# Prompt attention: a head pair's score maxima spread over eight groups, and three of its four transposes moved to the end of an earlier pair

## The chip, the cores and the metric

The kernel runs on one core of a Trainium2 chip. The metric is the device time of one execution, in microseconds (us); three executions are shown, and their median is the number that is compared. The profile comes from a further execution. TensorE (PE in the rows) does matrix products and transposes, VectorE (DVE) reductions and elementwise work, ScalarE (ACT) activations and copies out of PSUM, GpSimd (POOL) sums and fills, and SyncE (SP) only issues DMAs here. Each engine works through its own list of instructions in order; semaphores tie the lists together.

## What is computed

The whole kernel is one step of a two-layer encoder on 1024 prompt tokens and 8 running streams of 16 tokens. The change lies in the second layer's attention over the prompt alone: 16 heads of 64 dimensions, causal, with a decay between query and key that comes from a running sum of log forget values.

```python
s = jnp.einsum('bqhd,bkhd->bhqk', q, k).astype(jnp.float32) * (B_HD ** -0.5)
s = s + cum_q.transpose(0, 2, 1)[..., :, None] - cum_k.transpose(0, 2, 1)[..., None, :]
mask = q_pos[:, None] >= jnp.arange(k.shape[1])[None, :]
p = jax.nn.softmax(jnp.where(mask, s, -jnp.inf), axis=-1)
return jnp.einsum('bhqk,bkhd->bqhd', p.astype(v.dtype), v)
```

## The kernel before

The function is `fox_prompt`. It takes the heads in eight **pairs** `j` (two heads `e` of 64 rows fill the 128 partitions). For each pair four kinds of work are done ahead, while an earlier pair is still being worked on:

- `prep(j, n)`, n = 0 to 3: four transposes on TensorE turn half of the pair's K or Q (n = 0 K, 1 Q of tokens 0 to 511; n = 2 K, 3 Q of tokens 512 to 1023). ScalarE's `high` copies the result into `kx` or `qx` (two ACTIVATEs, L1825), VectorE's `low` puts the rounding rest into `ky` or `qy` (L1890).
- `maximum(j, e, n)`, 24 pieces a pair: approximate scores in one product, from which VectorE takes row maxima (`reduce_max`, L1898). The first piece of each head also waits for the semaphore `nc_loaded`, since a row pair of `kx` holds the negative running sum of the log forget values (`neg_cum_prompt`).
- `turn_max(j, e)`: the maxima of a head are turned, copied (`mrow`), and placed in `qx` by a small DMA.
- SyncE's DMAs: `load_kq` (K and Q of a pair into the one buffer `kq`, 512 KB each), `spread_halves` (four SBUF-to-SBUF copies of 256 KB), `load` (two small rows of `neg_cum_prompt` for `kx`, 8 KB in the two, and V, 512 KB), `place_max`. ScalarE's queue carries one more, `run_k` for the next stage (2048 KB), issued as pair 0 begins.

The pair itself then runs through 12 **groups**: two score products to a group, exponentials on ScalarE, sums on GpSimd, and after every second group the products with V (`weigh`). Scores run two groups ahead of `weigh`. The list `AHEAD_OF_GROUP` says which pieces of work for the next pair stand after the scores of group n, and every engine runs through the same list. The results of `prep`, `maximum`, `turn_max` and of the sums share three PSUM banks (`TURN = 3`, tile `fprompt_turn`) in the order of that list: `bank_free` waits until the piece three places earlier has been read.

Before the change the next pair's pieces stand so: group 0 has prep 0 and 1, group 1 has prep 2 and 3, groups 2 to 7 have four maxima each, turn_max follows in groups 6 and 8, groups 9 to 11 are empty. SyncE's list for pair j is

```python
load_kq(j + 1)       # waits until all four preps of pair j are turned
spread_halves(j)     # waits until ScalarE has copied all four
place_max(j, 0); place_max(j, 1)
load(j + 1)          # rows of neg_cum_prompt, and V
```

with line numbers 1604 and 1605 (K and Q), 1621 and 1622 (spread), 1626 (place_max), 1612 (rows of neg_cum_prompt) and 1615 (V).

Of the kernel before, what the change touches and what calls it, by code (L numbers as in the profile page):

```python
# [24 lines left out]
B_PAIRS = B_H // 2  # L25
# [133 lines left out]
def f32(ap):  # L159

    return ap.bitcast(fp32)
# [1351 lines left out]
def fox_prompt(nc, g, q_d, k_prompt, v_prompt, ncp_d, o_d, cache_k):  # L1513
    CPP = P
    SLOTS = 2
    QT = NP // 2
    BLOCKS = 2
    GROUPS = [(b, kt) for b in range(BLOCKS) for kt in range(QT * (b + 1))]
    NG = len(GROUPS)
# [4 lines left out]
    PREP = 4  # L1524
# [6 lines left out]

    PIECES = [(qt, a, min(a + CB, (qt + 1) * P)) for qt in range(NP) for a in range(0, (qt + 1) * P, CB)]
    NPC = len(PIECES)
    AHEAD_OF_GROUP = {0: [("prep", 0), ("prep", 1)], 1: [("prep", 2), ("prep", 3)]}
    for i in range(6):
        AHEAD_OF_GROUP[2 + i] = [("max", i // 3, 4 * (i % 3) + n) for n in range(4)]
    AHEAD_OF_GROUP[6] = AHEAD_OF_GROUP[6] + [("turn_max", 0)]
    AHEAD_OF_GROUP[8] = [("turn_max", 1)]
    SUMS_BATCH = {b + 1: u for b, u in UNIT_END.items()}

    def fillers(n):

        return AHEAD_OF_GROUP.get(n, [])


    shared = [(0, item) for n in range(NG) for item in fillers(n)]
    for j in range(B_PAIRS):
        for bt in range(BATCHES):
            if bt == 0 and j:
                shared.append((j - 1, ("sums", 1)))  # L1550
            if bt in SUMS_BATCH:
                shared.append((j, ("sums", SUMS_BATCH[bt])))
            if j + 1 < B_PAIRS:
                shared.extend((j + 1, item) for n in (2 * bt, 2 * bt + 1) for item in fillers(n))
    shared.append((B_PAIRS - 1, ("sums", 1)))
    order = {key: i for i, key in enumerate(shared)}

# [4 lines left out]
    with Scope(nc, "fprompt") as s:  # L1562
# [33 lines left out]
        with nc.Block() as block:  # L1596

            @block.sync
            def _(sp):
                def load_kq(j):  # L1600
                    cols = slice(j * CPP, (j + 1) * CPP)
                    if j:
                        wait(sp, turned, PREP * j)
                    sp.dma_start(kq[:, 0], kv[:, :, cols]).then_inc(k_loaded, 16)
                    sp.dma_start(kq[:, 1], qv[:, :, cols]).then_inc(q_loaded, 16)

                def load(j):
                    slot = j % SLOTS
                    if j >= SLOTS:
                        wait(sp, scores_ready, N * (j - 1))  # L1610
                    for e in range(2):
                        sp.dma_start(f32(kx[EXTRA_2[e], slot, e, :]), ncp_d[2 * j + e]).then_inc(nc_loaded, 16)
                    if j >= SLOTS:
                        wait(sp, weighed, BATCHES * (j - 1))
                    sp.dma_start(v[:, slot], vv[:, :, j * CPP:(j + 1) * CPP]).then_inc(v_loaded[slot], 16)

                def spread_halves(j):
                    slot = j % SLOTS
                    wait(sp, high_done, PREP * (j + 1))
                    for e in range(2):  # L1620
                        sp.dma_start(f32(ky[AWAY[e], slot, e, :]), f32(kx[HOME[e], slot, e, :])).then_inc(copied, 16)
                        sp.dma_start(f32(qy[HOME[e], slot, e, :]), f32(qx[HOME[e], slot, e, :])).then_inc(copied, 16)

                def place_max(j, e):
                    wait(sp, m_copied, 2 * j + e + 1)
                    sp.dma_start(f32(qx[EXTRA_1[e], j % SLOTS, e, :]).rearrange("l (t n) -> l t n", n=P), mrow[:, e, :]).then_inc(m_landed[e], 16)

                load_kq(0)
                wait(sp, zeroed, 2)
                load(0)  # L1630
                for j in range(B_PAIRS):
                    if j + 1 < B_PAIRS:
                        load_kq(j + 1)
                    spread_halves(j)
                    place_max(j, 0)
                    place_max(j, 1)
                    if j + 1 < B_PAIRS:
                        load(j + 1)

            @block.gpsimd  # L1640
            def _(pool):
# [46 lines left out]
            def _(pe):  # L1688
# [23 lines left out]
                def maximum(j, e, n):  # L1712
                    slot = j % SLOTS
                    qt, a, b = PIECES[n]
                    if n == 0:
                        pe.wait_ge(high_done, PREP * (j + 1))
                        pe.wait_ge(nc_loaded, 32 * (j + 1))
                        pe.wait_ge(zeroed, 2 if j < SLOTS else 2 * j)
                        pe.wait_ge(made, 3)
                        pe.wait_ge(ones_made, 2)  # L1720
                    bank_free(j, ("max", e, n))
                    to = bank(j, ("max", e, n))
                    last = b == (qt + 1) * P
                    ins = pe.matmul(to[:, 0:b - a], qx[:, slot, e, qt * P:(qt + 1) * P], kx[:, slot, e, a:b], start=True, stop=not last)
                    if last:
                        ins = pe.matmul(to[:, b - a - P:b - a], ident_r[:, :], mask_q[:, :], start=False, stop=True)
                    ins.then_inc(max_ready, 1)
# [50 lines left out]
                        ins = pe.transpose(ot[:, m, :], os[:, unit % 2, m * P:(m + 1) * P], g.ident[:, :])  # L1778
                    ins.then_inc(o_turned, 1)

                def fill(j, n):
                    for item in fillers(n):
                        if item[0] == "prep":
                            prep(j, item[1])
                        elif item[0] == "max":
                            maximum(j, item[1], item[2])
                        else:
                            turn_max(j, item[1])
# [5 lines left out]
                        scores(j + 1, n - N)  # L1794

                ones = g.one
                for n in range(NG):
                    fill(0, n)
                for n in range(4):
                    scores(0, n)  # L1800
                for j in range(B_PAIRS):
                    for bt in range(BATCHES):
                        for half in range(2):
                            ahead(j, 4 * bt + 4 + 2 * half)
                            ahead(j, 4 * bt + 5 + 2 * half)
                            if half == 0:
                                if bt == 0 and j:
                                    turn_out(j - 1, 1)
                                if bt in SUMS_BATCH:
                                    turn_out(j, SUMS_BATCH[bt])  # L1810
                            if j + 1 < B_PAIRS:
                                fill(j + 1, 2 * bt + half)
                        weigh(j, bt)
                turn_out(B_PAIRS - 1, 1)

# [1 line left out]
            def _(act):  # L1817
# [29 lines left out]
                        act.wait_ge(o_turned, unit - 1)  # L1847
                    act.activation(os[:, unit % 2, :], po[unit % 2][:, :], ACT.Copy).then_inc(o_copied, 1)

                def fill(j, n):  # L1850
                    for item in fillers(n):
                        if item[0] == "prep":
                            high(j, item[1])
                        elif item[0] == "turn_max":
                            copy_max(j, item[1])
# [4 lines left out]
                    elif j + 1 < B_PAIRS:  # L1860
                        exponential(j + 1, n - N)

                for n in range(NG):
                    fill(0, n)
                for n in range(4):
                    exponential(0, n)
                act.dma_start(g.run_k[:, :, :], cache_k[0].rearrange("(t p) h d -> p t (h d)", p=P)).then_inc(g.run_k_loaded, 16)
                for j in range(B_PAIRS):
                    for bt in range(BATCHES):
                        for half in range(2):  # L1870
                            ahead(j, 4 * bt + 4 + 2 * half)
                            ahead(j, 4 * bt + 5 + 2 * half)
                            if half == 0:
                                if bt == 0 and j:
                                    copy_out(j - 1, 1)
                                if bt in SUMS_BATCH:
                                    copy_out(j, SUMS_BATCH[bt])
                            if j + 1 < B_PAIRS:
                                fill(j + 1, 2 * bt + half)
                copy_out(B_PAIRS - 1, 1)  # L1880

            @block.vector
            def _(dve):
# [53 lines left out]
                    dve.wait_ge(cum_ready, 7 + 2 * i)  # L1937
                    dve.tensor_tensor(g.cum_hl[2 * B_H:3 * B_H, i, :], g.ncd[:, i, :], f32(g.cum_hl[0:B_H, i, :]), ALU.subtract).then_inc(cum_ready, 1)

                def fill(j, n):  # L1940
                    for item in fillers(n):
                        if item[0] == "prep":
                            low(j, item[1])
                        elif item[0] == "max":
                            reduce_max(j, item[1], item[2])
                            if item[2] == NPC - 1:
                                negate(j, item[1])
# [3 lines left out]
                dve.tensor_copy(mask_k[:, :], g.mask_kq[:, 0, :]).then_inc(made, 1)  # L1951
                dve.memset(mx[:, :, :, :], MX).then_inc(made, 1)
                dve.wait_ge(made, 4)
                for n in range(NG):
                    fill(0, n)
                for j in range(B_PAIRS):
                    for bt in range(BATCHES):
                        for half in range(2):
                            if half == 0:
                                if bt == 0 and j:  # L1960
                                    scale_out(j - 1, 1)
                                if bt in SUMS_BATCH:
                                    scale_out(j, SUMS_BATCH[bt])
                            if j + 1 < B_PAIRS:
                                fill(j + 1, 2 * bt + half)
                    if j == 0:
                        select_heads()
                    split_cumulative(j)
# [388 lines left out]
```

## Time and profile before

| | us |
|---|---|
| median of three executions | 3707.41 |
| lowest, highest | 3703.96, 3712.02 |
| the profiled execution, its own time | 3702.33 |
| its span in the trace | 3700.9 |
| of that: prompt attention, all eight pairs from the first scores on | 306 |

The profiled execution's own time is 1.4 us above its span. All times of events below count from the start of the span. Prompt attention's preparation begins at about 2195 us and its first scores at 2226 us; its last outputs are written before 2543 us. One pair takes about 39.6 us there. Engines are barred from the next stage until this one has ended, so time in it adds to the kernel's time.

### The profile page before, as it was taken

How to read it: one execution, taken by the hardware profiler on the slowest of the kernel's cores; microseconds unless marked ns; L12 is line 12 of the kernel's file. 1: busy time of each engine (PE TensorE's matmuls, PEld its weight loads, DVE VectorE, ACT ScalarE, POOL GpSimd, SP SyncE). 2: the span in 40 equal slices, each digit the busy share in tenths (PEclk: the TensorE clock that was granted, in tenths of full speed). 3: DMA queues.
4: the chain of work that ended last, by engine and by line, in shares of the span. 5: the costliest groups of instructions: out<-in, count | busy, mean ns of one | idle time of the engine just before them, and what ended most of it. 6: DMA issues, size and time to landing. Idle time of an engine off the chain costs nothing. (4 is left out here: it accounts for less than half of the span.)

```text
span 3700.9 us, 44090 instructions
## 1 busy us (share of the span) xinstructions
PE 3307.5 (89%) x17420; PEld 2844.9 (77%) x17420; DVE 1265.9 (34%) x1953; ACT 630.6 (17%) x1255; POOL 1207.5 (33%) x690
## 2 busy tenths in 40 slices
PE   7996696579999999997989948887868999999999
PEld 6885574468999999986867836665556899999998
DVE  3001333733323332336216155552333422332233
ACT  3111121211000000002112114443311100000000
POOL 5330121532333234304323115563042233323430
PEclk9998556789999999998989969998878999999999
DMA  4220312411111111102212123324641111111111
GB/s 148 89 84 30 80 63 56 156 43 35 57 45 34 34 51 45 40 1 86 86 64 88 63 60 93 92 64 147 232 151 40 35 57 45 34 34 55 46 36 52
DMA packets 177300, 254.41 MB, mean 69 GB/s; under 512 B 33684, under 2 KB 114840, under 8 KB 177160
## 3 DMA queue, kind: packets, MB, share of 16 engines
q1 hardware_dynamic: 140808, 183.45, 16.0%
q10 hardware_dynamic: 34448, 64.01, 4.9%
q0 software_dynamic: 1920, 5.24, 0.5%
q8 instruction: 85, 1.39, 0.2%
q14 instruction: 39, 0.32, 0.0%
HBM read 194.23 MB, written 50.44 MB: 66 GB/s over the span
## 5 line engine op out<-in xcount | busy, mean ns | idle before, releaser
L799 DVE TENSOR_TENSOR g_x<-ffn_y,g_x 128x512 f32<-128x512 f32 x396 | 273.9, 692 | 419.4 <-PE ffn_y L726 419.4
L791 DVE TENSOR_TENSOR ffn_hid<-ffn_up,ffn_hid 128x384 f32<-128x384 f32 x132 | 73.6, 558 | 706.3 <-PE ffn_up L705 706.3
L724 PE MATMUL ffn_y<-ffn_down_h,ffn_hid_h 128*128 128x512 f32 x792 | 308.2, 389 | 4.2 <-issue 4.2
L726 PE MATMUL ffn_y<-ffn_down_h,ffn_hid_l 128*128 128x512 f32 x792 | 308.5, 390 | 0.0
L725 PE MATMUL ffn_y<-ffn_down_l,ffn_hid_h 128*128 128x512 f32 x792 | 308.5, 389 | 0.0
L61 POOL TENSOR_TENSOR ffn_down_h<-ffn_raw_a,g_one 128x2048 fp32r<-128x2048 f32 x22 | 80.2, 3647 | 646.9 <-PE ffn_y L726 646.9
L760 ACT ACTIVATE ffn_hid_h<-ffn_hid 128x384 fp32r<-128x384 f32 x132 | 69.5, 527 | 996.7 <-DVE ffn_hid L791 996.7
L61 POOL TENSOR_TENSOR ffn_gate_h<-ffn_raw_a,g_one 128x1024 fp32r<-128x1024 f32 x44 | 88.7, 2015 | 330.1 <-DMA ffn_raw_a<-in_w_gu_dram 247.5
L703 PE MATMUL ffn_gate<-A_xth,ffn_gate_h 128*128 128x384 f32 x528 | 178.1, 337 | 7.1 <-DVE A_xtl L328 7.1
L703 PE MATMUL ffn_gate<-B_xth,ffn_gate_h 128*128 128x384 f32 x528 | 177.9, 337 | 6.9 <-DVE B_xtl L328 6.9
L1654 POOL TENSOR_TENSOR fprompt_acc<-fprompt_acc,fprompt_prob 128x512 f32<-128x512 f32 (+3 forms) x160 | 151.6, 948 | 90.5 <-ACT fprompt_prob L1841 75.0
L490 PE MATMUL w_in_y<-w_in_wh,A_xth 128*128 128x512 f32 x432 | 170.4, 394 | 8.3 <-POOL w_in_wl L447 8.3
L705 PE MATMUL ffn_gate<-A_xtl,ffn_gate_h 128*128 128x384 f32 x528 | 177.1, 336 | 0.0
L705 PE MATMUL ffn_gate<-B_xtl,ffn_gate_h 128*128 128x384 f32 x528 | 177.1, 335 | 0.0
L704 PE MATMUL ffn_gate<-B_xth,ffn_gate_l 128*128 128x384 f32 x528 | 177.1, 335 | 0.0
L704 PE MATMUL ffn_gate<-A_xth,ffn_gate_l 128*128 128x384 f32 x528 | 177.1, 335 | 0.0
L705 PE MATMUL ffn_up<-B_xtl,ffn_up_h 128*128 128x384 f32 x528 | 176.5, 334 | 0.0
L705 PE MATMUL ffn_up<-A_xtl,ffn_up_h 128*128 128x384 f32 x528 | 176.5, 334 | 0.0
L703 PE MATMUL ffn_up<-A_xth,ffn_up_h 128*128 128x384 f32 x528 | 176.5, 334 | 0.0
L703 PE MATMUL ffn_up<-B_xth,ffn_up_h 128*128 128x384 f32 x528 | 176.5, 334 | 0.0
L704 PE MATMUL ffn_up<-A_xth,ffn_up_l 128*128 128x384 f32 x528 | 176.4, 334 | 0.0
L704 PE MATMUL ffn_up<-B_xth,ffn_up_l 128*128 128x384 f32 x528 | 176.4, 334 | 0.0
(462 smaller groups left out, 7762.1 us busy)
## 6 DMA issues: line engine op xcount, KB each, us to landing
ffn_raw_b<-in_w_gu_dram SPq DMA_DIRECT2D x22, 1024.0 KB
ffn_raw_a<-in_w_down_dram SPq DMA_DIRECT2D x22, 1024.0 KB
ffn_raw_a<-in_w_gu_dram SPq DMA_DIRECT2D x20, 1024.0 KB, 5.2
frun_v<-in_cache_v_dram SPq DMA_DIRECT2D x8, 2048.0 KB, 10.0
B_run_k<-in_cache_k_dram SPq DMA_DIRECT2D x7, 2048.0 KB
qkvo<-w_in_stage ACTq DMA_DIRECT2D x54, 256.0 KB, 2.0
w_in_raw<-in_w_in_a_dram SPq DMA_DIRECT2D x24, 512.0 KB, 3.6
out_dram<-w_kvf_stage ACTq DMA_DIRECT2D x36, 256.0 KB, 2.0
```

Source lines behind the costliest of these rows:

```text
L61: return pool.tensor_tensor(out, in_, ones, ALU.mult)
L490: pe.matmul(psum[bank][:, :], xth[:, k, xs], wh[:, par, k], start=(k == 0), stop=False)
L703: pe.matmul(banks[j][:, :], h[:, f, k], xth[:, k, thirds[j]], start=(k == 0), stop=False)
L704: pe.matmul(banks[j][:, :], l[:, f, k], xth[:, k, thirds[j]], start=False, stop=False)
L705: ins = pe.matmul(banks[j][:, :], h[:, f, k], xtl[:, k, thirds[j]], start=False, stop=(k == KC - 1))
L724: pe.matmul(yp[c][:, :], hh[:, f, ts], dh[:, f, cs], start=(f == 0), stop=False)
L725: pe.matmul(yp[c][:, :], hh[:, f, ts], dl[:, f, cs], start=False, stop=False)
L726: ins = pe.matmul(yp[c][:, :], hl[:, f, ts], dh[:, f, cs], start=False, stop=(f == FG - 1))
L760: act.activation(hh[:, f, thirds[j]], hid[:, thirds[j]], ACT.Copy).then_inc(hid_high, 1)
L791: dve.tensor_tensor(hid[:, thirds[j]], up[j][:, :], hid[:, thirds[j]], ALU.mult).then_inc(prod_done, 1)
L799: dve.tensor_tensor(xs, yp[c][:, :], xs, ALU.add).then_inc(added, 1)
L1654: pool.tensor_tensor(to, to, new, ALU.add).then_inc(summed, 1)
```

## The change

The maxima of the next pair are spread over groups 0 to 7, with 2, 3, 3, 3, 3, 3, 3 and 4 to a group. Group 0 of pair j holds prep 3 of pair j+1 ahead of its two maxima; preps 0, 1 and 2 of pair j+2 stand in groups 9, 10 and 11. Maxima of queries 0 to 511 wait only for preps 0 and 1. In SyncE's list, `load` moves from behind `place_max` of the pair before to a place between `spread_halves` and `place_max` of its own pair; pair 0's stays at the start.

```diff
-    AHEAD_OF_GROUP = {0: [("prep", 0), ("prep", 1)], 1: [("prep", 2), ("prep", 3)]}
-    for i in range(6):
-        AHEAD_OF_GROUP[2 + i] = [("max", i // 3, 4 * (i % 3) + n) for n in range(4)]
...
+    FIRST_PARTS = PREP - 1
+    MAXIMA = [(e, n) for e in range(2) for n in range(NPC)]
+    AHEAD_OF_GROUP = {0: [(1, ("prep", FIRST_PARTS))]}
+    taken = 0
+    for n, count in enumerate((2, 3, 3, 3, 3, 3, 3, 4)):
+        AHEAD_OF_GROUP.setdefault(n, []).extend((1, ("max", e, i)) for e, i in MAXIMA[taken:taken + count])
+        taken += count
+    AHEAD_OF_GROUP[6].append((1, ("turn_max", 0)))
+    AHEAD_OF_GROUP[8] = [(1, ("turn_max", 1))]
+    for n in range(FIRST_PARTS):
+        AHEAD_OF_GROUP[NG - FIRST_PARTS + n] = [(2, ("prep", n))]
...
                     spread_halves(j)
+                    if j:
+                        load(j)
                     place_max(j, 0)
                     place_max(j, 1)
-                    if j + 1 < B_PAIRS:
-                        load(j + 1)
...
                 def maximum(j, e, n):
                     slot = j % SLOTS
                     qt, a, b = PIECES[n]
+                    pe.wait_ge(high_done, PREP * j + (2 if qt < QT else PREP))
                     if n == 0:
-                        pe.wait_ge(high_done, PREP * (j + 1))
                         pe.wait_ge(nc_loaded, 32 * (j + 1))
...
-                for n in range(NG):
-                    fill(0, n)
+                fill(BEFORE)
                 for n in range(4):
                     scores(0, n)
+                fill(START)
```

`BEFORE` is all of pair 0's work and `START` is preps 0 to 2 of pair 1; ScalarE and VectorE have the same lists. The order on the engines follows. TensorE, the beginning of a middle pair's group 0, before (`fprompt_turn` are the three banks; rows with `fprompt_kq` are preps, rows L1724 maxima; sums and the turned outputs of the pair that has just ended stand first):

```order
L1772 MATMUL fprompt_turn<-g_one,fprompt_acc 128x1 x8
L1778 MATMUL fprompt_o_turn<-g_ident,fprompt_os 128x128 x4
L1709 MATMUL fprompt_turn<-g_ident,fprompt_kq 128x128 x8
L1746 MATMUL fprompt_scores<-fprompt_qx,fprompt_kx 128x128
L1747 MATMUL fprompt_scores<-fprompt_qy,fprompt_ky 128x128
...
L1709 MATMUL fprompt_turn<-g_ident,fprompt_kq 128x128 x8
L1762 MATMUL fprompt_o_psum<-fprompt_prob,fprompt_v 64x512 x2
...
L1724 MATMUL fprompt_turn<-fprompt_kx,fprompt_qx 128x128
L1726 MATMUL fprompt_turn<-fprompt_mask_q,fprompt_ident_r 128x128
```

The same place of the changed kernel (its lines 1718 and 1733 are the ones that were 1709 and 1724):

```order
L1781 MATMUL fprompt_turn<-g_one,fprompt_acc 128x1 x8
L1787 MATMUL fprompt_o_turn<-g_ident,fprompt_os 128x128 x4
L1718 MATMUL fprompt_turn<-g_ident,fprompt_kq 128x128 x4
L1733 MATMUL fprompt_turn<-fprompt_kx,fprompt_qx 128x128
L1735 MATMUL fprompt_turn<-fprompt_mask_q,fprompt_ident_r 128x128
L1733 MATMUL fprompt_turn<-fprompt_kx,fprompt_qx 128x256
L1735 MATMUL fprompt_turn<-fprompt_mask_q,fprompt_ident_r 128x128
L1755 MATMUL fprompt_scores<-fprompt_qx,fprompt_kx 128x128
```

Two preps of four transposes stood between the turned outputs and the scores, and two more after those; now one prep stands there, and the pair's first maximum is the very next instruction. SyncE's list around one pair, before:

```order
L1604 DMA fprompt_kq<-out_dram 128x8x128
L1605 DMA fprompt_kq<-fox_q 128x8x128
L1621 DMA fprompt_ky<-fprompt_kx 64x1024
L1622 DMA fprompt_qy<-fprompt_qx 64x1024
L1621 DMA fprompt_ky<-fprompt_kx 64x1024
L1622 DMA fprompt_qy<-fprompt_qx 64x1024
L1626 DMA fprompt_qx<-fprompt_mrow 2x8x128 x2
L1612 DMA fprompt_kx<-neg_cum_prompt 2x1024 x2
L1615 DMA fprompt_v<-out_dram 128x8x128
```

and of the changed kernel (1613, 1614 load K and Q, 1630 and 1631 spread, 1621 and 1624 are `load`, 1635 is `place_max`):

```order
L1613 DMA fprompt_kq<-out_dram 128x8x128
L1614 DMA fprompt_kq<-fox_q 128x8x128
L1630 DMA fprompt_ky<-fprompt_kx 64x1024
L1631 DMA fprompt_qy<-fprompt_qx 64x1024
L1630 DMA fprompt_ky<-fprompt_kx 64x1024
L1631 DMA fprompt_qy<-fprompt_qx 64x1024
L1621 DMA fprompt_kx<-neg_cum_prompt 2x1024 x2
L1624 DMA fprompt_v<-out_dram 128x8x128
L1635 DMA fprompt_qx<-fprompt_mrow 2x8x128 x2
```

The rows of `neg_cum_prompt` stood in the cycle of the pair before their own, at its end; they now stand in their own pair's cycle, behind K, Q and the four copies.

## Rows read from the trace of the kernel before

**Rows 1.** Busy time by stretch: the pairs of prompt attention, granted clock as PEclk

```profile
core 0: us, PE busy (x) PEld busy (x) DVE busy (x) ACT busy (x) POOL busy (x), PEclk, DMA share, GB/s
2226.00:2532.00 306.00, 275.48 (x1603) 192.37 (x1602) 161.87 (x318) 133.27 (x279) 186.97 (x208) 0.97 0.30 77
```

**Rows 2.** Waits of TensorE, 2226 to 2532: total us, times, longest

```profile
PE fprompt_turn L1724 <- DVE fprompt_mx L1898: 13.0, 26, 1.3
PE fprompt_turn L1709 <- DVE fprompt_ky L1890: 9.0, 7, 1.3
PE fprompt_turn L1724 <- DVE fprompt_o L1919: 2.6, 7, 0.4
PE fprompt_turn L1724 <- DVE fprompt_qy L1890: 2.5, 7, 0.4
```

**Rows 3.** Timeline of TensorE in pair 2: start, duration, instruction, [idle before]

```profile
2315.56 0.63 PE L1709 MATMUL fprompt_turn<-g_ident,fprompt_kq 128*128 128x128 f32 x4 [1.29 <-DVE fprompt_ky L1890]
...
2318.80 0.22 PE L1724 MATMUL fprompt_turn<-fprompt_kx,fprompt_qx 128*128 128x128 f32 x1
...
2322.62 0.39 PE L1724 MATMUL fprompt_turn<-fprompt_kx,fprompt_qx 128*128 128x256 f32 x1 [0.33 <-DVE fprompt_mx L1898]
```

**Rows 4.** Timeline of SyncE's queue at the same time

```profile
2304.42 0.73 SPq L1612 DMA_DIRECT2D fprompt_kx<-neg_cum_prompt  x2
...
2316.22 0.40 SPq L1604 DMA_DIRECT2D fprompt_kq<-out_dram  x1
...
2318.00 0.60 SPq L1621 DMA_DIRECT2D fprompt_ky<-fprompt_kx  x1
...
2321.80 0.60 SPq L1622 DMA_DIRECT2D fprompt_qy<-fprompt_qx  x1
```

**Rows 5.** The fourth copy alone (L1622, issued at 2321.80): time to landing

```profile
DMA to landing us min/median/max: 6.8/6.8/6.8
```

**Rows 6.** The first copy alone (L1621, issued at 2318.00): time to landing

```profile
DMA to landing us min/median/max: 5.9/5.9/5.9
```

**Rows 7.** The last pair's prep 3, first and fourth copy, from two timelines

```profile
2473.71 0.63 PE L1709 MATMUL fprompt_turn<-g_ident,fprompt_kq 128*128 128x128 f32 x4 [1.29 <-DVE fprompt_ky L1890]
...
2476.15 0.54 SPq L1621 DMA_DIRECT2D fprompt_ky<-fprompt_kx  x1
...
2478.04 1.23 SPq L1622 DMA_DIRECT2D fprompt_qy<-fprompt_qx  x1
```

**Rows 8.** The last pair's first copy (L1621, issued at 2476.15)

```profile
DMA to landing us min/median/max: 3.0/3.0/3.0
```

**Rows 9.** The last pair's fourth copy (L1622, issued at 2478.04)

```profile
DMA to landing us min/median/max: 5.7/5.7/5.7
```

**Rows 10.** A small DMA (8 KB in two) on an empty queue, and its reader

```profile
2226.39 0.64 SPq L1626 DMA_DIRECT2D fprompt_qx<-fprompt_mrow  x1
...
2228.47 0.77 PE L1746 MATMUL fprompt_scores<-fprompt_qx,fprompt_kx 128*128 128x512 f32 x1 [1.38 <-DMA fprompt_qx<-fprompt_mrow]
```

**Rows 11.** Busy time and granted clock by stretch (columns of Rows 1)

```profile
2316.20:2328.60 12.40, 11.25 (x67) 8.00 (x67) 8.47 (x17) 5.48 (x10) 7.57 (x8) 1.00 0.76 186
...
1666.40:1670.20 3.80, 0.00 (x0) 0.00 (x0) 1.29 (x2) 0.09 (x1) 0.00 (x0) 0.51 0.89 346
1670.20:1676.70 6.50, 4.73 (x19) 4.12 (x20) 5.89 (x9) 4.02 (x9) 6.40 (x3) 0.50 0.09 17
...
2328.60:2332.00 3.40, 3.40 (x11) 2.92 (x12) 2.42 (x7) 1.19 (x2) 0.88 (x2) 0.50 0.33 96
...
2509.50:2512.90 3.40, 3.40 (x15) 2.46 (x16) 0.90 (x2) 0.56 (x2) 1.64 (x3) 0.50 0.00 0
```

**Rows 12.** Timeline of ScalarE: the two copies of one prep

```profile
2236.37 1.19 ACT L1825 ACTIVATE fprompt_kx<-fprompt_turn 64x512 fp32r<-64x512 f32 x2
```

**Rows 13.** DMA from 2226 to 2532: rate in 40 slices, a DMA of ScalarE's queue

```profile
GB/s 95 360 167 2 2 36 97 215 70 3 3 77 255 81 1 6 69 220 127 1 3 71 180 163 0 6 70 128 201 18 3 72 34 107 67 1 3 0 69 4
...
B_run_k<-in_cache_k_dram ACTq DMA_DIRECT2D x1, 2048.0 KB
```

More of the change, by code:

```diff
@@ L1533, in fox_prompt, with fillers @@
     NPC = len(PIECES)
-    AHEAD_OF_GROUP = {0: [("prep", 0), ("prep", 1)], 1: [("prep", 2), ("prep", 3)]}
-    for i in range(6):
-        AHEAD_OF_GROUP[2 + i] = [("max", i // 3, 4 * (i % 3) + n) for n in range(4)]
-    AHEAD_OF_GROUP[6] = AHEAD_OF_GROUP[6] + [("turn_max", 0)]
-    AHEAD_OF_GROUP[8] = [("turn_max", 1)]
-    SUMS_BATCH = {b + 1: u for b, u in UNIT_END.items()}
-    def fillers(n):
-        return AHEAD_OF_GROUP.get(n, [])
-    shared = [(0, item) for n in range(NG) for item in fillers(n)]
+    FIRST_PARTS = PREP - 1
[9 more added lines that the diff above has]
+        AHEAD_OF_GROUP[NG - FIRST_PARTS + n] = [(2, ("prep", n))]
+    SUMS_BATCH = {b + 1: u for b, u in UNIT_END.items()}
+    def fillers(j, n):
+        return [(j + dj, item) for dj, item in AHEAD_OF_GROUP.get(n, []) if j + dj < B_PAIRS]
+    BEFORE = ([(0, ("prep", n)) for n in range(PREP)] + [(0, ("max", e, n)) for e, n in MAXIMA]
+              + [(0, ("turn_max", e)) for e in range(2)])
+    START = [(1, ("prep", n)) for n in range(FIRST_PARTS)]
+    shared = BEFORE + START
     for j in range(B_PAIRS):
@@ L1552, in fox_prompt @@
                 shared.append((j, ("sums", SUMS_BATCH[bt])))
-            if j + 1 < B_PAIRS:
-                shared.extend((j + 1, item) for n in (2 * bt, 2 * bt + 1) for item in fillers(n))
+            for n in (2 * bt, 2 * bt + 1):
+                shared.extend(fillers(j, n))
     shared.append((B_PAIRS - 1, ("sums", 1)))
@@ L1634, in _ @@
                     spread_halves(j)
+                    if j:
+                        load(j)
                     place_max(j, 0)
                     place_max(j, 1)
-                    if j + 1 < B_PAIRS:
-                        load(j + 1)
             @block.gpsimd
@@ L1779, in turn_out, with fill @@
                     ins.then_inc(o_turned, 1)
-                def fill(j, n):
-                    for item in fillers(n):
+                def fill(items):
+                    for j, item in items:
                         if item[0] == "prep":
@@ L1810, in _ @@
                                     turn_out(j, SUMS_BATCH[bt])
-                            if j + 1 < B_PAIRS:
-                                fill(j + 1, 2 * bt + half)
+                            fill(fillers(j, 2 * bt + half))
                         weigh(j, bt)
@@ L1848, in copy_out, with fill @@
                     act.activation(os[:, unit % 2, :], po[unit % 2][:, :], ACT.Copy).then_inc(o_copied, 1)
-                def fill(j, n):
-                    for item in fillers(n):
+                def fill(items):
+                    for j, item in items:
                         if item[0] == "prep":
@@ L1861, in ahead @@
                         exponential(j + 1, n - N)
-                for n in range(NG):
-                    fill(0, n)
+                fill(BEFORE)
                 for n in range(4):
                     exponential(0, n)
+                fill(START)
                 act.dma_start(g.run_k[:, :, :], cache_k[0].rearrange("(t p) h d -> p t (h d)", p=P)).then_inc(g.run_k_loaded, 16)
@@ L1877, in _ @@
                                     copy_out(j, SUMS_BATCH[bt])
-                            if j + 1 < B_PAIRS:
-                                fill(j + 1, 2 * bt + half)
+                            fill(fillers(j, 2 * bt + half))
                 copy_out(B_PAIRS - 1, 1)
@@ L1938, in split_cumulative, with fill @@
                     dve.tensor_tensor(g.cum_hl[2 * B_H:3 * B_H, i, :], g.ncd[:, i, :], f32(g.cum_hl[0:B_H, i, :]), ALU.subtract).then_inc(cum_ready, 1)
-                def fill(j, n):
-                    for item in fillers(n):
+                def fill(items):
+                    for j, item in items:
                         if item[0] == "prep":
@@ L1953, in _ @@
                 dve.wait_ge(made, 4)
-                for n in range(NG):
-                    fill(0, n)
+                fill(BEFORE)
+                fill(START)
                 for j in range(B_PAIRS):
@@ L1963, in _ @@
                                     scale_out(j, SUMS_BATCH[bt])
-                            if j + 1 < B_PAIRS:
-                                fill(j + 1, 2 * bt + half)
+                            fill(fillers(j, 2 * bt + half))
                     if j == 0:
```

## The prediction, made before the changed kernel was run

> **What bounds the kernel now.** I looked at busy time by stretch first, then at TensorE's waits, then at the timelines of TensorE and SyncE around one pair, and last at the landings of single DMAs. Prompt attention's pairs last 306 us, and TensorE is busy for 275.5 of them [rows 1], with the other engines well below. TensorE works through its list in order, so this stage gets shorter only where TensorE waits less, and longer by whatever makes it wait more; a barrier ends the stage, so nothing of it is covered by the next one. TensorE's waits are few [rows 2]: 13.0 us in 26 places for VectorE's row maxima (four maxima share three banks, so the fourth waits until the first has been read, 0.33 us in [rows 3]), 9.0 us in seven places for `low` ahead of the fourth prep (1.29 us each, again the three banks), 2.5 us for `low` ahead of a pair's third maximum, and 2.6 us for outputs.
>
> **The change part by part.**
>
> *What it removes.* With three maxima to a group each finds its bank read, and a single prep in group 0 no longer has three others ahead of it. So 13.0 + 9.0 + 2.5 = 24.5 us can go [rows 2]. Group 7 keeps four maxima, seven times 0.33 us = 2.3 us; the 2.6 us for outputs stay, since the sums still stand in front of maxima in group 4. I take -22, and bounds of -24.5 and -15 (as the waits partly come back in another group).
>
> *What it moves on TensorE and ScalarE.* The transposes and maxima are the same in number, so TensorE's busy time is unchanged. ScalarE gets the copies of three preps, 1.2 us each [rows 12], in groups 9 to 11, between exponentials for which TensorE waits; over the stage ScalarE is busy for 133 of 306 us [rows 1], and the score products run two groups ahead. Between 0 and 1 us a pair: 0 to 7 us, I take +2, near the end with slack.
>
> *What it adds: a wait for the rows of `neg_cum_prompt`.* This is the term that decides. The first maximum of a pair waits until these rows have landed. Before, they were issued at 2304.42 [rows 4], and the maximum that reads them ran at 2318.80 [rows 3], 14 us later: fully covered. Now two things happen at once. The maximum stands directly behind prep 3 on TensorE, with no instruction between. And SyncE issues the rows only in the pair's own cycle, behind `load_kq`, which itself waits until prep 3 is turned, and behind the four copies, which wait for ScalarE's copy of prep 3. So nothing of that chain can start before TensorE is already at the waiting maximum, and everything that TensorE has left stands behind that maximum: scores, `weigh`, the other maxima. ScalarE, VectorE and GpSimd run dry behind it.
>
> The length of the chain can be read off, because it already runs in this order; it is merely covered now. In pair 2, prep 3 ends at 2315.56 + 0.63 = 2316.19 [rows 3]; K is issued at 2316.22, the first copy at 2318.00, and the fourth copy is issued from 2321.80 to 2322.40 [rows 4]. While it runs, TensorE works for 11.25 of 12.40 us [rows 11]; this cover is what the new order takes away. The rows then take two more issues. Lower bound: if they pass all that is queued, they land as a small DMA on an empty queue does, 2228.47 - 2226.39 = 2.1 us after its issue [rows 10]; with half of the 0.73 us of the two issues [rows 4] that is 2322.40 + 0.36 + 2.1 = 2324.9, or 8.6 us after prep 3. Upper bound: they come behind the last byte of the fourth copy, 2321.80 + 6.8 = 2328.6 [rows 4, 5], 12.4 us after prep 3. The queue is seen to hold up what is behind K and Q: the same first copy lands after 5.9 us behind them [rows 6] and after 3.0 us in the last pair, which has no K and Q ahead [rows 8]. So I lean to the upper end, though two small rows need not meet the slowest of the 16 engines: 11.0 us for each of the six pairs with a K and Q load. In the last pair prep 3 ends at 2474.34 and the fourth copy is issued until 2479.27 [rows 7] and lands at 2478.04 + 5.7 = 2483.7 [rows 9]: between 7.4 and 9.4 us, I take 8.5. In sum 6 x 11.0 + 8.5 = 74.5 us (59 to 84).
>
> A rule of the Trainium skill speaks for the lower end: DMA: Bandwidth & Descriptors, Queues, rings and completion order, says that completion does not follow the order of issue over all engines, so that a later small DMA on few engines can finish while an earlier one still runs on the others. By it alone the sum of this term would be nearer to 59 than to 84. The 5.9 against 3.0 us agree with its other half, that each engine takes its descriptors in order.
>
> *The first pair.* Its preps 0 to 2 now stand together at the start, so ScalarE has six copies and two exponentials ahead of the copy of prep 3, some 3 us more before the spread can be issued (1.2 us to a prep [rows 12]). And `run_k`, 2048 KB, is issued after these copies instead of before them; at the 360 GB/s seen [rows 13] it takes about 6 us on the same DMA engines. I take +5, between 0 and 10.
>
> *The clock.* Where TensorE idled between two stages (1666.4 to 1670.2, no busy time), the granted clock had fallen to half (1.2 instead of 2.4 GHz) and stayed there for 6.5 us after work began again; inside this stage half-clock stretches last 3.4 us [rows 11]. A stall of 8 to 12 us should cost one of them: 3.4 to 6.5 us of work at half speed, 1.7 to 3.25 us lost, seven times 12 to 23 us. Three such stretches of 3.4 us are in the stage already (the first and the last are shown), 5 us lost, which partly go. I take +13 (7 to 23).
>
> *Sum:* 74.5 + 5 + 13 - 22 + 2 = +72.5 us, with all bounds together +41 to +109. On the profiled execution's own 3702.3 us (span 3700.9) that gives 3774.8. The median of the runs shown is 5.1 us above that execution, so I predict 3780 for a median, 2.0% slower.
>
> **The rivals.** Differences of 0.2%, 7 us, are about what a measurement of this kernel can tell from none.
>
> 1. *The rows overtake the queue.* The 59 us apply, the first pair costs 2, the clock 11: +52, 3760. For it: the rows are two short pieces that use few engines. Against it: the 5.9 against 3.0 us [rows 6, 8]. The page named above belongs here. 15%.
> 2. *The rows come last and the clock stays down.* 84 us, 20 for the clock, 8 for the first pair, 4 on ScalarE: +94, 3801. For it: the 6.8 us of the fourth copy [rows 5] and the 6.5 us stretch [rows 11]. Against it: those engines that are done early. 15%.
> 3. *Faster: the rows are there in time, and only the removed waits count.* -22 + 2 = -20, 3687. It needs the rows within (22 - 2) / 7 = 2.9 us of prep 3's end. The place is the first maximum of each pair. Against it stands that SyncE's issues alone take 6.2 us after prep 3 [rows 3, 4], and that prep 3 is what they wait for; only another order of issue than the list's could do it. 3%.
> 4. *No change*, as the wait happens to be about as long as what is won, 2.9 us: excluded by the same rows but for an error in reading. 2%.
>
> **How the numbers follow.** The forecast (a wait of 10 to 12 us at seven places, 3768 to 3792) has 65%; rivals 1 and 2 have 15% each and are slower too; 3 has 3%, 4 has 2%. Slower is thus 95%, same 2%, faster 3%. The range runs from 3752, below rival 1, to 3806, above rival 2, and leaves out the two others and the far ends of the bounds.
>
> **What would show it.** In the changed profile TensorE's waits must have a new line at the head: the first maximum of a pair (L1733) waiting for the DMA of `neg_cum_prompt` into `fprompt_kx`, seven times, 8 to 13 us each, some 75 us in all. The waits for `fprompt_mx` and `fprompt_ky` should be near zero. PEclk should read 0.50 after each of the seven stalls, and the stage should take about 378 us instead of 306. SyncE's timeline should show L1621 behind the fourth copy, with TensorE idle meanwhile. The prediction is wrong if the rows land within 3 us, if TensorE has work ahead of that maximum that I did not see, or if the stage outside these stalls loses or gains more than 20 us.

## The result, and the profile after

The changed kernel took 3773.97 us (median of 4 runs, 3756.95 to 3778.81), the kernel before, beside it, 3708.51 us (median of 4, 3703.96 to 3712.02). The ratio of the means is 1.0169, with a 95% interval of 1.0135 to 1.0203: slower by 1.7%. The forecast was 3780 us, with a range of 3752 to 3806.

The profiled execution took 3772.88 us, 70.55 us more than the one of before. From its page, the span and the line of TensorE:

```profile
span 3771.4 us, 44266 instructions
...
PE 3323.5 (88%) x17420; PEld 2861.1 (76%) x17420; DVE 1267.6 (34%) x1953; ACT 629.0 (17%) x1255; POOL 1208.8 (32%) x690
```

The first view is the stage. From here on it runs from the first scores to the last turned output, which in the kernel before is this stretch (columns of [rows 1]):

```profile
2225.80:2537.10 311.30, 278.31 (x1623) 194.77 (x1622) 162.08 (x319) 133.87 (x280) 189.08 (x211) 0.97 0.29 76
```

and in the changed kernel, with the stall of pair 1 and the two stretches behind it below:

```profile
2227.70:2612.20 384.50, 294.32 (x1622) 209.30 (x1622) 167.13 (x319) 131.71 (x279) 189.06 (x211) 0.82 0.25 61
2289.80:2301.20 11.40, 0.00 (x1) 0.04 (x1) 7.59 (x11) 1.18 (x2) 0.05 (x1) 0.51 0.94 213
2301.20:2307.10 5.90, 5.90 (x21) 4.13 (x23) 2.56 (x5) 0.55 (x2) 0.91 (x2) 0.50 0.15 37
2307.10:2312.00 4.90, 4.90 (x31) 3.37 (x27) 2.45 (x6) 2.17 (x4) 2.38 (x3) 1.00 0.00 0
```

The stage is 73.2 us longer; the rest of the span is 2.7 us shorter. Of the 73.2 us, 16.0 are TensorE's busy time (294.32 against 278.31), and 57.2 its idle time (90.2 against 33.0). The same matmuls are busy for longer because the clock is at 1.2 GHz more of the time: 2 x (1 - 0.82) x 384.5 gives about 138 us at half clock, before about 19. Some 71 of the 138 us lie in the seven stalls themselves, where TensorE has nothing that they could slow down. TensorE's waits in this stage, as in [rows 2]:

```profile
PE fprompt_turn L1733 <- issue: 65.4, 6, 11.8
PE fprompt_turn L1733 <- DMA fprompt_kx<-neg_cum_prompt: 15.0, 1, 15.0
PE fprompt_turn L1733 <- DVE fprompt_o L1926: 3.3, 7, 0.8
PE fprompt_turn L1781 <- POOL fprompt_acc L1663: 2.5, 1, 2.5
PE fprompt_turn L1733 <- DVE fprompt_mx L1905: 2.5, 7, 0.4
```

Seven new stalls stand at the head, 80.4 us in all. The wait for `fprompt_mx` fell from 13.0 to 2.5 us; those for `fprompt_ky` (9.0) and `fprompt_qy` (2.5) are gone. Only one stall names the DMA of `neg_cum_prompt`; six are put down to "issue", time for which the trace shows no releaser. That they have the same cause has to come from timelines and experiments. TensorE's and SyncE's timelines in pair 1, which answer to [rows 3] and [rows 4]:

```profile
2289.17 0.60 PE L1718 MATMUL fprompt_turn<-g_ident,fprompt_kq 128*128 128x128 f32 x4
2301.20 0.45 PE L1733 MATMUL fprompt_turn<-fprompt_kx,fprompt_qx 128*128 128x128 f32 x1 [11.43 <-issue]
```

```profile
2289.80 0.40 SPq L1613 DMA_DIRECT2D fprompt_kq<-out_dram  x1
2290.24 0.57 SPq L1614 DMA_DIRECT2D fprompt_kq<-fox_q  x1
2291.02 1.18 SPq L1630 DMA_DIRECT2D fprompt_ky<-fprompt_kx  x1
...
2294.36 1.47 SPq L1631 DMA_DIRECT2D fprompt_qy<-fprompt_qx  x1
2295.88 1.39 SPq L1621 DMA_DIRECT2D fprompt_kx<-neg_cum_prompt  x2
2297.32 0.40 SPq L1624 DMA_DIRECT2D fprompt_v<-out_dram  x1
```

TensorE is done with prep 3 at 2289.77 and has nothing until 2301.20. The chain that it waits for starts at 2289.80 and issues the rows from 2295.88 to 2297.27, behind K, Q and the four copies.

### The profile page after: what moved, and what is told of

It reads as the page before. It is cut to its first block and busy times, and to the rows that moved or that the text cites. A ratio compares the mean times of both kernels' runs of the same rounds, so it can differ in the third digit from the quotient of the medians.

```text
span 3771.4 us, 44266 instructions
## 1 busy us (share of the span) xinstructions
PE 3323.5 (88%) x17420; PEld 2861.1 (76%) x17420; DVE 1267.6 (34%) x1953; ACT 629.0 (17%) x1255; POOL 1208.8 (32%) x690
```

## The experiments

Every run is timed beside the kernel before on its own chip; that kernel's median there was between 3693.54 us (beside 1 to 4) and 3708.51 us, so the ratios, not the medians, compare runs. The stage is that of the profiled execution; idle is its length less TensorE's busy time, and half clock is 2 x (1 - PEclk) x length.

| kernel | median us | ratio [95%] | stage us | PE busy | idle | half clock |
|---|---|---|---|---|---|---|
| before | 3708.51 | 1 | 311.3 | 278.3 | 33.0 | 19 |
| changed | 3773.97 | 1.0169 [1.0135, 1.0203] | 384.5 | 294.3 | 90.2 | 138 |
| changed, again | 3774.92 | 1.0207 [1.0160, 1.0254] | 383.9 | 292.6 | 91.3 | 138 |
| 1 `load` back | 3705.55 | 1.0057 [1.0011, 1.0104] | 313.2 | 286.4 | 26.8 | 56 |
| 2 only `load` moved | 3780.10 | 1.0251 [1.0179, 1.0323] | 378.7 | 292.9 | 85.8 | 83 |
| 3 rows ahead of K, Q | 3709.95 | 1.0055 [1.0014, 1.0096] | 321.6 | 289.2 | 32.4 | 64 |
| 4 rows ahead of copies | 3745.01 | 1.0142 [1.0070, 1.0215] | 345.2 | 290.7 | 54.5 | 83 |
| 5 work in the stall | 3759.68 | 1.0134 [1.0074, 1.0193] | 371.3 | 338.3 | 33.0 | 45 |
| 6 = 1, VectorE earlier | 3688.66 | 0.9953 [0.9914, 0.9992] | 305.3 | 285.5 | 19.8 | 49 |
| 6 again | 3684.84 | 0.9963 [0.9932, 0.9994] | 306.8 | 287.3 | 19.5 | 49 |
| 7 = 6, no maxima in group 0 | 3691.44 | 0.9986 [0.9950, 1.0021] | 308.0 | 274.9 | 33.2 | 18 |
| 8 = 6, six groups of four | 3688.63 | 0.9980 [0.9942, 1.0018] | 298.6 | 277.5 | 21.1 | 24 |
| 8 again | 3678.21 | 0.9979 [0.9937, 1.0020] | 303.4 | 285.7 | 17.8 | 42 |
| 9 before, VectorE earlier | 3702.30 | 1.0007 [0.9975, 1.0038] | 310.2 | 279.6 | 30.6 | 19 |

The medians move for reasons outside the stage, too: the rest of the span was between 3348.2 (6 again) and 3397.8 us (4), in lines that these kernels share, and the kernel before itself ran from 3649.92 to 3721.45 us in 23 runs beside 8 again and 9. For differences under 10 us the stage tells more than the median, and one profile of it less than two: the two of kernel 8 differ by 4.8 us, and the kernel before has only one.

**1. `load` back in its old place**, the rest of the change kept.

```diff
-                    if j:
-                        load(j)
                     place_max(j, 0)
                     place_max(j, 1)
+                    if j + 1 < B_PAIRS:
+                        load(j + 1)
```

> The changed kernel with one thing undone: SyncE's load of a pair (rows of neg_cum_prompt, V) stands again behind place_max of the pair before. Theory A, the place of the rows in SyncE's list is the whole loss: the seven stalls at a pair's first maximum go, with the half-clock work behind them, and the waits for VectorE that the new order removed stay away, so about 20 us below the kernel before, 3682 to 3696. Rival B, the new order on TensorE and ScalarE (preps in groups 9 to 11, maxima already in group 0) is what costs: still 40 us or more above the kernel before, 3750 or more.

The seven stalls are gone, so they come from the place of `load` (3 and 4 show that it is the rows in it); but the gain that was expected didn't come. TensorE's waits there:

```profile
PE fprompt_turn L1733 <- DVE fprompt_o L1926: 16.7, 13, 7.3
PE fprompt_turn L1781 <- POOL fprompt_acc L1663: 2.5, 1, 2.5
PE fprompt_turn L1733 <- DVE fprompt_mx L1905: 2.5, 7, 0.4
```

A new wait for `fprompt_o` takes the place of the ones removed: group 0's second maximum needs the bank that holds the sums of the pair before, and VectorE comes to read them only behind `low` and `split_cumulative`, which stand between two pairs in its list. VectorE's timeline, and the maximum on TensorE's:

```profile
2359.44 1.39 DVE L1897 TENSOR_TENSOR fprompt_ky<-fprompt_turn,fprompt_kx 64x512 fp32r<-64x512 f32 x2 [0.58 <-ACT fprompt_kx L1833]
2360.87 0.48 DVE L1943 CAST B_cum_hl<-B_ncd 16x528 fp32r<-16x528 f32 x1
2361.38 1.12 DVE L1945 TENSOR_TENSOR B_cum_hl<-B_ncd,B_cum_hl 16x528 fp32r<-16x528 f32 x1
2362.53 0.21 DVE L1921 RECIPROCAL fprompt_rinv<-fprompt_turn 128x8 f32<-128x8 f32 x1
2362.78 0.69 DVE L1926 TENSOR_TENSOR fprompt_o<-fprompt_o_turn,fprompt_rinv 128x512 f32<-128x512 f32 x1
```

```profile
2363.61 0.36 PE L1733 MATMUL fprompt_turn<-fprompt_kx,fprompt_qx 128*128 128x256 f32 x1 [1.60 <-DVE fprompt_o L1926]
```

The split lasts 1.6 us here, as long as the wait; once, behind `select_heads` as well, the wait is 7.33 us. Idle time fell by 6.2 us, busy time rose by 8.1 us with the clock.

**2. Only `load` moved**, in the kernel before: the same edit the other way.

> The kernel before with only SyncE's list changed: load of a pair behind its spread_halves. Theory A: TensorE has 2.6 us of work between prep 3 and the first maximum there, so seven stalls of 6 to 9 us, about 59 us, and 5 to 12 us of half clock: 3760 to 3785. Rival B: the first maximum stands two groups later than in the changed kernel and the list on TensorE is the old one, so no loss: 3700 to 3715.

The move alone costs nearly the whole loss: the stage is 67.4 us longer, against 73.2. The first maximum waits 58.3 us in seven places:

```profile
PE fprompt_turn L1724 <- issue: 58.3, 7, 8.8
```

That is 8.3 us each. In this order some 2.6 us of work stand between prep 3 and that maximum (2318.80 - 2316.19, [rows 3]). From the end of prep 3 to the maximum it takes 11.0 to 11.6 us in the first six pairs and 9.1 us in the last. In the changed kernel, where nothing stands between, it is 11.1 to 11.8 us in the five middle pairs and 8.5 us in the last. So the order of the maxima only took the last cover away. The first pair alone differs, 11.5 us here and 15.0 us there: its surplus comes with the new order.

**3 and 4. The rows ahead of K and Q, or between these and the copies**, in the changed kernel, with `load` cut in two: `load_rows` issues the rows, and `load` keeps V behind the copies.

The edit of 3, and below it that of 4 (without the cut of `load`):

```diff
+                    if j:
+                        wait(sp, turned, PREP * (j + 1))
+                        load_rows(j)
                     if j + 1 < B_PAIRS:
                         load_kq(j + 1)
                     spread_halves(j)
```

```diff
                     if j + 1 < B_PAIRS:
                         load_kq(j + 1)
+                    else:
+                        wait(sp, turned, PREP * (j + 1))
+                    if j:
+                        load_rows(j)
                     spread_halves(j)
```

> The changed kernel with the two rows of neg_cum_prompt issued ahead of K and Q in the same cycle, still only after prep 3 is turned; V stays behind the spread. Theory A, what stands ahead of the rows on the queue sets the length of the stall: about 2.5 us at each of the seven places (issue 0.7, then 2.1 us as on an empty queue) instead of 11.5, no fall of the clock: 3698 to 3715. Rival C, any wait of the first maximum for something issued after prep 3 costs as much, since the copies and K and Q fill the DMA engines anyway: 3750 or more.

> As the one before, but the rows stand between K and Q and the four copies. Theory A with the queue served in order: the rows come behind 1 MB of K and Q, about 6 us after prep 3 in six pairs and 2.5 in the last, some 38 us in all and 5 of half clock: 3720 to 3742. Theory A with the rows overtaking K and Q: 3.5 us in six pairs, 24 us in all: 3705 to 3719.

In 3 the maximum runs 1.90 us after the rows' first issue, with a stall of 1.93 us (the trace names a copy of ScalarE as its end, so the rows may have been there a little earlier); an empty queue took 2.1 us [rows 10], for one DMA of 8 KB, while the rows are two of 8 KB each (16 KB in all, where the text ahead of the prediction has 8). Only the expected "no fall of the clock" was missed: kernel 3 has 64 us at half clock, and its stage is 10.3 us longer than before. SyncE's row and TensorE's in kernel 3:

```profile
2313.78 0.56 SPq L1621 DMA_DIRECT2D fprompt_kx<-neg_cum_prompt  x2
```

```profile
2315.68 0.30 PE L1740 MATMUL fprompt_turn<-fprompt_kx,fprompt_qx 128*128 128x128 f32 x1 [1.93 <-ACT fprompt_qx L1840]
```

In kernel 4, with K and Q ahead, the same rows take 5.82 us from issue to maximum:

```profile
2289.03 1.10 SPq L1621 DMA_DIRECT2D fprompt_kx<-neg_cum_prompt  x2
```

```profile
2294.85 0.45 PE L1741 MATMUL fprompt_turn<-fprompt_kx,fprompt_qx 128*128 128x128 f32 x1 [6.92 <-issue]
```

So these few rows don't pass K and Q, which are issued ahead of them. In the five middle pairs the stall is 1.9 to 2.1 us with nothing ahead, 6.1 to 6.9 us with K and Q, and 11.1 to 11.8 us with K, Q and four copies. The overtaking theory falls; 4 is slower still than the other one allowed (44.3 us of stalls in all, where some 38 were expected).

Whether it is SyncE's own queue that holds the rows, or any transfer that was issued earlier, isn't separated: no run puts the rows on another engine's queue. The first pair of kernel 3 speaks for the second. There nothing is ahead of the rows in SyncE's list, but `run_k` went out on ScalarE's queue 2 us earlier, and the stall is 5.48 us:

```profile
2224.32 0.39 ACTq L1882 DMA_DIRECT2D B_run_k<-in_cache_k_dram  x1
...
2226.35 0.60 SPq L1621 DMA_DIRECT2D fprompt_kx<-neg_cum_prompt  x2
...
2231.80 0.44 PE L1740 MATMUL fprompt_turn<-fprompt_kx,fprompt_qx 128*128 128x128 f32 x1 [5.48 <-DMA fprompt_kx<-neg_cum_prompt]
```

**5. Work in the stall.** Ahead of the waiting maximum, 34 matmuls of 512 columns into its bank, which it overwrites; a pair's wait for the rows moves behind them. The rows come nearly as late as before; only TensorE isn't idle.

```diff
+                    if n == 0 and e == 0 and j:
+                        for _ in range(34):
+                            pe.matmul(to[:, :], ident_r[:, :], ky[:, 1 - slot, 0, 0:CB], start=True, stop=True)
+                        pe.wait_ge(nc_loaded, 32 * (j + 1))
```

> The changed kernel with 34 extra matmuls of 512 columns, whose result is overwritten, between prep 3 and a pair's first maximum, 7 to 8 us of the time in which TensorE waits anyway. Theory A, part of the loss is half-clock work behind the stalls: the clock falls less or not at all, the maxima still start when the rows land, and the time is 8 to 18 us below the changed kernel. Rival F, the work behind a stall is set by other engines and the half clock costs nothing: within 4 us of the changed kernel, or above it.

TensorE's timeline in pair 1, and two stretches as in [rows 1], that of pair 1 and the first 5 us behind the stall of pair 2:

```profile
2287.99 0.60 PE L1718 MATMUL fprompt_turn<-g_ident,fprompt_kq 128*128 128x128 f32 x4
2288.35 7.99 PE L1735 MATMUL fprompt_turn<-fprompt_ky,fprompt_ident_r 128*128 128x512 f32 x34
2299.17 0.33 PE L1738 MATMUL fprompt_turn<-fprompt_kx,fprompt_qx 128*128 128x128 f32 x1 [2.84 <-DMA fprompt_kx<-neg_cum_prompt]
```

```profile
2283.00:2300.00 17.00, 14.16 (x89) 11.93 (x88) 11.59 (x18) 5.45 (x12) 4.72 (x7) 1.00 0.63 151
...
2346.47:2351.47 5.00, 5.00 (x19) 3.85 (x21) 2.56 (x5) 0.55 (x2) 0.91 (x2) 0.50 0.17 41
```

The maximum still runs 10.6 us after prep 3 (2288.59 to 2299.17), now with the DMA named, and the clock stays at 2.4 GHz. Behind pair 2's stall, and some others, it still falls to 1.2 GHz. The stage is 12.6 us and the median 15.2 us below the changed kernel on the same chip (the run "again" above). Of the 12.6 us, 3.2 are shorter waits: from prep 3 to the maximum the seven pairs take 77.7 us here and 80.8 us there. The other 9.4 us are put down to the half clock behind the stalls, as far as this kernel avoids it. The medians, of four and five runs, show no more than the direction, since the two intervals overlap. Of that second run of the changed kernel was expected:

> The changed kernel once more, on the chip of the runs beside it, so that they can be compared with it. Both theories: 1.4 to 2.0% above the kernel before.

**6. VectorE earlier**: kernel 1, with `select_heads` and `split_cumulative` behind group 8 instead of at a pair's end.

```diff
                             fill(fillers(j, 2 * bt + half))
-                    if j == 0:
-                        select_heads()
-                    split_cumulative(j)
+                            if bt == 4 and half == 0:
+                                if j == 0:
+                                    select_heads()
+                                split_cumulative(j)
```

> The first experiment (load back in its old place) with VectorE's split_cumulative and, in pair 0, select_heads moved from the end of a pair to behind its group 8. Theory D: the gain missing there is the wait of group 0's second maximum, whose bank holds the sums until VectorE has scaled the outputs, and VectorE comes to that late. TensorE's wait for fprompt_o (16.7 us there) falls to 8 us or less, and the time is 8 to 16 us below that experiment's, 0.1 to 0.4% below the kernel before. Rival E, the wait only gives way to another one or to the clock: as that experiment, 0.2 to 0.8% above the kernel before.

> The experiment with the load in its old place and VectorE's split_cumulative earlier, once more, on the chip of the run beside it. Theory D: 0.1 to 0.6% below the kernel before; the stage about 305 us in the profile, TensorE idle for about 20 us of it. Rival G, the first look was a draw of luck: no difference from the kernel before, or above it.

TensorE's longest waits there, in the first of the two runs:

```profile
PE fprompt_turn L1733 <- DVE fprompt_qy L1897: 6.3, 7, 1.2
PE fprompt_turn L1733 <- DVE fprompt_o L1926: 5.2, 12, 0.8
```

The wait for `fprompt_o` goes from 16.7 to 5.2 and 4.6 us, the stage is 6 to 8 us shorter than kernel 1's, and both ratios lie below 1, if only just. This is what the new order gains without its loss, once VectorE's work moves with it: 13 us of idle time, of which 4.5 to 6.0 us are left in the length of the stage. The ratios would be 14 to 17 us; what goes beyond the stage's 4.5 to 6.0 us lies outside it or in the spread of the runs.

**7 and 8. Other counts for the groups**, on kernel 6: (0, 3, 3, 3, 3, 4, 4, 4), and (0, 0, 4, 4, 4, 4, 4, 4), which is the old spread with only the preps moved.

> As the one before, and group 0 has no maxima (0, 3, 3, 3, 3, 4, 4, 4), so that no piece there needs the bank of the sums. Theory D: the wait for fprompt_o falls to about 3 us, that for fprompt_mx rises to 6 or 7, all waits of TensorE in the stage together under 15 us instead of 33, and the time is 15 to 25 us below the kernel before, 0.4 to 0.7%. Rival E: no faster than the kernel before, since the half clock takes the place of the waits.

> As the one beside it, but with the maxima again in six groups of four (0, 0, 4, 4, 4, 4, 4, 4), only the preps moved. Theory H, the two parts of the change add up: the waits for fprompt_ky and fprompt_qy stay small, those for fprompt_mx come back to about 13 us, and the stage is 8 to 12 us longer than with eight groups. Rival I, the wait for a bank's maxima costs little because the clock holds better with six groups: the stage within 4 us of that with eight groups, and less half clock.

> The version with the preps moved, six groups of four maxima, load in its old place and VectorE's work behind group 8, a second time, beside the kernel before on the same chip. Theory L (its stage is really shorter): stage 296 to 301 us again, TensorE's half-clock time in it under 30 us, and a time 0.2 to 0.5% below the kernel before. Rival M (the 298.6 us were one lucky execution): stage 304 us or more, with half-clock time of 45 us or more as in the version with eight groups.

Kernel 7 missed: the waits for `fprompt_mx` came back (14.0 us in 21 places), and those for `fprompt_qy` grew to 11.1 us. It is no faster than the kernel before, as the rival had it, but not for the rival's reason, since it has only 18 us at half clock. Kernel 8 has the shortest stage, where a longer one was expected by one theory, though it has more waits for maxima than 6 (12.0 us in 24 places). That it keeps the clock better was read from the first run (24 us at half clock); the second had 42 us with the same instructions, which lies between its two theories. So spreading the maxima over eight groups isn't shown to cost clock. Whether 6 or 8 is the better stays open: the stage speaks for 8, the medians don't tell them apart.

**9. VectorE earlier in the kernel before**, the same edit as 6 alone.

> The kernel before, with nothing changed but VectorE's order: the head selection and the split of the cumulative products stand behind group 8 of a pair instead of behind its last group. It asks which part of the gain of the version with six groups of four (stage 298.6 us against 311.3 us before, from the first scores to the last turned output) comes from VectorE's order alone. Theory J (the gain needs the three preps in the last groups): the preps of the next pair stay in groups 0 and 1, TensorE still waits about 9 us for fprompt_ky and about 13 us for fprompt_mx, and VectorE's late work was no cause of those waits, since the fourth prep waits for a bank and not for the sums. Stage 308 to 313 us, time within 0.2% of before. Theory K (VectorE's order is the gain): with the head selection and the split gone from the pair's end, VectorE comes to low earlier, the wait for fprompt_ky goes from 9 us to under 3 us, the stage to 302 us or less, and the time is 0.2 to 0.4% shorter.

No change (waits 8.1 us for `fprompt_ky`, 11.7 for `fprompt_mx`). The edit pays only where preps have left group 0, and preps only where the edit is made (kernel 1 against 6).

## Why the prediction was right, point by point

**The wait.** 74.5 us and 5 for the first pair were forecast; 80.4 us were measured, six of them 8.5 to 11.8 us and the first pair's 15.0. The last pair's, 8.50 us, is the term's own value. The chain was read from a trace in which it ran covered; uncovered it ran about as fast (the fourth copy landed 12.4 us after prep 3 there and 11.8 us here, in pair 1). The first pair's surplus, 5 us in the forecast, was 3.5 us against experiment 2, where it has none. Experiments 1 and 2 show that it is the move of `load`, 3 and 4 that it is the rows' place in the order of issue. One step was wrong in form only: the trace names the DMA once, not seven times.

**In order or overtaking.** The last copy's time to landing in pair 1 of the changed kernel:

```profile
DMA to landing us min/median/max: 7.2/7.2/7.2
```

It was issued at 2294.36 and landed at 2301.6, 0.4 us after the maximum that needs the later rows. So the rule of the Trainium skill (DMA: Bandwidth & Descriptors, Queues, rings and completion order) holds in the trace, completion out of order of issue, but is worth tenths here. Rival 1, beside which it stands, would have needed 8.7 us from prep 3 (2324.9 - 2316.19; the prediction has 8.6) and not 11.4. Rival 2's 12.4 us weren't reached either.

**Removed waits.** -22 us forecast; 10.5 (`fprompt_mx`) + 9.0 + 2.5 = 22.0 measured. `fprompt_o` gave 0.7 us of it back. The forecast had a gap here that cost it nothing: it took it that the 2.6 us for outputs stay. They do only because the stall gives VectorE time; with `load` back they are 16.7 us (experiment 1), and rival 3's 3687 would not have come even with the rows in time. Kernel 1 is at 3705.55.

**The clock.** +13 us forecast, 16.0 us more busy time measured, of which experiment 5 gives back 9.4. PEclk reads 0.50 in the first 5 us behind each of the seven stalls, as forecast. In pair 1 the half clock lasts 5.9 us after the stall, in the first pair 7.8; the forecast went by 3.4 to 6.5. That the stall makes the clock fall isn't shown for every pair, though. In pair 2 it fell 2.1 us before the stall, with TensorE busy all the while:

```profile
2327.50:2337.70 10.20, 10.19 (x76) 7.92 (x74) 4.09 (x7) 7.94 (x18) 7.77 (x11) 1.00 0.00 1
2337.70:2339.80 2.10, 2.10 (x11) 1.71 (x10) 2.00 (x4) 0.00 (x0) 1.15 (x2) 0.53 0.00 0
```

**ScalarE's copies.** +2 us forecast; no wait shows it (for `fprompt_prob` TensorE waits 0.2 us in one place, before and after).

**The sum.** +72.5 us forecast for the profiled execution, +70.55 measured. That they are so close is in part luck: the first pair (15.0 against 16.0 us) and ScalarE's copies came out below the forecast, the middle pairs and the clock above it, and the rest of the span, for which nothing was forecast, was 2.7 us shorter. The medians differ by 65.5; the 5.1 us that the prediction added to get from the profiled execution to a median were 1.1 us in the changed kernel (3773.97 - 3772.88).

## What to carry to other kernels

Before a load is moved down a queue, write out what its reader stands behind: if the queue's head waits for the instruction just ahead of that reader, the whole chain is exposed, once per pass. A wait removed on one engine counts only if the next one in line doesn't last as long: here VectorE's work between pairs had to move together with the preps (experiments 1, 6 and 9). And test the halves of a change alone: one half cost 67 us and hid that the other gains nothing by itself (kernel 1: a stage 1.9 us longer).

## What the runs showed of the hardware that wasn't expected

The granted clock fell to half where TensorE had hardly idled. In kernel 6 (columns of [rows 1]):

```profile
2264.80:2275.00 10.20, 9.96 (x71) 7.45 (x69) 9.82 (x11) 7.20 (x15) 8.49 (x11) 1.00 0.19 55
2275.00:2281.80 6.80, 6.41 (x21) 3.92 (x21) 4.08 (x8) 1.20 (x4) 0.91 (x2) 0.50 0.96 224
```

TensorE was busy for 9.96 of the 10.20 us ahead of the fall and went to 1.2 GHz for 6.8 us all the same. In the last 3 us ahead of the fall it worked mainly on 16 products of one column (128x1, 1.92 us) and eight transposes; whether that matters isn't shown. Kernel 6 has eleven stretches at half clock in the stage, five of them behind 10.2 us in which TensorE was busy for more than 9.7 us, and the kernel before has one such, too (at 2509.4, behind 10.06 us). All stretches together make 49 us in kernel 6, against 19 in the kernel before, which idles more (33.0 against 19.8 us); they take back some 7 to 9 us of busy time of the 13 us of idle time that it saves. What sets them off stays open: kernel 8 had 24 us at half clock in one execution and 42 in another.
